# The gate product and the diagonal of each expert row, made on ScalarE instead of VectorE

## What was changed

Behind each gelu, ScalarE multiplies the gelu of the row with its gate (in place, one column) and then makes the diagonal from `dup` with that product as its scale. VectorE's instruction, which did both in one, is gone, and with it VectorE's waits for the gelu and for a free diagonal. ScalarE waits for the gates of a round ahead of its first row. A semaphore counts the gated values.

```diff
-    s_dot, s_gelu, s_diag, s_val = sem("acts_made"), sem("gelu_made"), sem("diag_made"), sem("rows_added")
+    s_dot, s_gelu, s_gated, s_diag, s_val = sem("acts_made"), sem("gelu_made"), sem("gelu_gated"), sem("diag_made"), sem("rows_added")
...
                     act.wait_ge(s_dot, j + 1)
                     A(gel[:, j:j + 1], acts[:, j:j + 1], ACT.Gelu).then_inc(s_gelu, 1)
+                    if i == 0:
+                        act.wait_ge(s_gate, 2 * r + 2)
+                    act.wait_ge(s_gelu, j + 1)
+                    A(gel[:, j:j + 1], gel[:, j:j + 1], ACT.Copy, scale=gate[:, j:j + 1]).then_inc(s_gated, 1)
+                    if j >= DIAGS:
+                        act.wait_ge(s_val, j - DIAGS + 1)
+                    act.wait_ge(s_gated, j + 1)
+                    A(diag[j % DIAGS][:], dup[:], ACT.Copy, scale=gel[:, j:j + 1]).then_inc(s_diag, 1)
...
                 V_.scalar_tensor_tensor(out=u, in0=u, scalar=1.0, in1=XF[:], op0=ALU.mult, op1=ALU.mult,
                                         accum_out=acts[:, j:j + 1]).then_inc(s_dot, 1)
-                if j >= DIAGS:
-                    dve.wait_ge(s_val, j - DIAGS + 1)
-                dve.wait_ge(s_gelu, j + 1)
-                V_.tensor_scalar(diag[j % DIAGS][:], dup[:], gel[:, j:j + 1], gate[:, j:j + 1], ALU.mult, ALU.mult)\
-                    .then_inc(s_diag, 1)
```

## The program it belongs to

```python
qh = (xb @ w_q).reshape(PEER_BLOCK, PEER_HEADS, 2, PEER_DK // 2)
sc = jnp.einsum('thpd,hpnd->thpn', qh, subkeys).astype(jnp.float32)
s1, i1 = lax.top_k(sc[:, :, 0], PEER_TOPK)
s2, i2 = lax.top_k(sc[:, :, 1], PEER_TOPK)
comb = (s1[..., :, None] + s2[..., None, :]).reshape(PEER_BLOCK, PEER_HEADS, PEER_TOPK * PEER_TOPK)
top, pos = lax.top_k(comb, PEER_TOPK)
e = (jnp.take_along_axis(i1, pos // PEER_TOPK, axis=-1) * N_KEYS
     + jnp.take_along_axis(i2, pos % PEER_TOPK, axis=-1))
gate = jax.nn.softmax(top, axis=-1)
act = jnp.einsum('thkd,td->thk', u_tab[e], xb).astype(jnp.float32)
hid = (gate * jax.nn.gelu(act, approximate=False)).astype(xb.dtype)
return jnp.einsum('thk,thkd->td', hid, v_tab[e])
```

## Where the time went without the edit

| | |
|---|---|
| time, median of 3 runs | 407.1 us (405.01 to 407.6) |
| profiled execution, span of the slowest core | 403.9 us (cores 398.4 to 403.9 us) |
| TensorE matmul busy | 313.4 us, 78% |
| VectorE busy | 269.1 us, 67% |
| ScalarE busy | 140.4 us, 35% |
| GpSimd busy | 151.0 us, 37% |
| DMA read | 103.96 MB, 258 GB/s over the span |
| steps of the experts (first and last dot product) | 179.5 to 377.6 us |

### One profiled run, no edit

One profiled execution on the slowest core, in us unless ns is written; L12 is line 12 of the kernel. 1 busy time (PEld: TensorE's weight loads), 2 busy tenths in 40 slices (PEclk: granted clock), 3 DMA queues, 4 the chain that ended last, 5 costly groups with the idle time before them and its releaser, 6 DMA issues.

```text
span 403.9 us, 4497 instructions; the slowest of 8 cores (398.4 to 403.9 us)
## 1 busy us (share of the span) xinstructions
PE 313.4 (78%) x1516; PEld 214.0 (53%) x1516; DVE 269.1 (67%) x677; ACT 140.4 (35%) x253; POOL 151.0 (37%) x115
## 2 busy tenths in 40 slices
PE   5898799999999659709936899368977676567793
PEld 4677589999999658605412245123542232222283
DVE  2643868874645953995498874988678876886314
ACT  4676177436444233700223012032210303430162
POOL 3403802623142840772353444633422344415003
PEclk9999899999999958957979899798998989999898
DMA  7999634444969935895996999989999999999300
GB/s 178 332 335 353 208 145 161 154 182 162 330 187 308 311 110 206 254 308 193 289 311 210 306 343 342 347 301 303 323 335 333 345 339 339 343 342 322 130 2 26
DMA packets 18405, 104.50 MB, mean 259 GB/s; under 512 B 2512, under 2 KB 3664, under 8 KB 6992
## 3 DMA queue, kind: packets, MB, share of 16 engines
q0 software_dynamic: 9504, 67.11, 50.1%
q1 hardware_dynamic: 8880, 37.12, 27.4%
HBM read 103.96 MB, written 0.26 MB: 258 GB/s over the span
## 4 chain that ended last, share of the span: by engine, by line
PE 41%; DVE 29%; DMA 16%; ACT 6%; issue 3%; SPq 3%; POOL 1%; DVEq 0%; ACTq 0%; POOLq 0%
PE bank L807 12%; DMA expert_row<-uv,expert 8%; DVE expert_row L1433 7%; DMA w_raw<-weights 5%; DVE diag L1438 5%; DVE hit L1411 4%; PE bank L570 4%; PE bank L558 4%; PE bank L559 4%; PE bank L560 4%; PE bank L571 4%; DMA expert_row<-uv,last_expert_parts 2%; PE bank L581 2%; ACT gelu L1054 2%; DVE gate L1422 1%
## 5 line engine op out<-in xcount | busy, mean ns | idle before, releaser
L807 PE MATMUL bank<-expert_row,diag 128*128 128x512 f32 x256 | 135.2, 667 | 65.4 <-DVE diag L1438 63.1
L807 PEld LDWEIGHTS bank<-expert_row,diag 128*128 128x128 f32 x256 | 49.3, 208 | 141.9 <-issue 138.7
L516 POOL DMA_INDIRECT expert_row<-uv,expert x62 | 66.9, 1080 | 126.3 <-PE bank L807 109.9
L1433 DVE SCALAR_TENSOR_TENSOR expert_row<-expert_row,xf 128x1024 f32<-128x1024 f32 x64 | 78.2, 1222 | 13.6 <-DMA expert_row<-uv,expert 12.2
L476 POOL TENSOR_TENSOR w_low<-w_raw,w_high 128x2048 fp32r<-128x2048 f32 x9 | 43.7, 4851 | 76.9 <-ACT w_high L874 76.9
L1054 ACT ACTIVATE gelu<-acts 128x1 f32<-128x1 f32 x64 | 12.9, 202 | 137.9 <-DVE expert_row L1433 137.8
L1438 DVE TENSOR_SCALAR diag<-dup,gelu,gate 128x128 f32<-128x128 f32 x64 | 32.9, 514 | 34.1 <-ACT gelu L1054 33.4
L874 ACT ACTIVATE w_high<-w_raw 128x2048 fp32r<-128x2048 f32 x18 | 34.2, 1907 | 11.7 <-PE bank L560 8.8
L558 PE MATMUL bank<-w_high,xg_t_high 128*128 128x256 f32 x128 | 36.7, 287 | 0.0
L559 PE MATMUL bank<-w_low,xg_t_high 128*128 128x256 f32 x128 | 36.2, 283 | 0.0
L560 PE MATMUL bank<-w_high,xg_t_low 128*128 128x256 f32 x128 | 36.2, 283 | 0.0
(11 more groups left out here) (250 smaller groups left out, 518.0 us busy)
## 6 DMA issues: line engine op xcount, KB each, us to landing
w_raw<-weights SPq DMA_DIRECT2D x20, 1024.0 KB, 8.9
x_t<-x_t SPq DMA_DIRECT2D x8, 256.0 KB, 7.4
x_rows<-x SPq DMA_DIRECT2D x4, 512.0 KB, 16.1
w_raw_row<-weights SPq DMA_DIRECT2D x2, 1024.0 KB, 7.7
w_raw_mixed<-weights SPq DMA_DIRECT2D x2, 1024.0 KB, 4.8
w_raw<-weights SPq DMA_DIRECT2D x4, 256.0 KB, 7.1
w_ple<-w_ple SPq DMA_DIRECT2D x2, 512.0 KB, 5.2
keys_t<-keys_t SPq DMA_DIRECT2D x1, 1024.0 KB, 4.9
```

What stands on the lines that cost most here:

```text
L516: nc.gpsimd.indirect_dma_start(row[j % RING][:], None, ins["uv"], bass.IndirectOffsetOnAxis(ap=expert[:, j:j + 1], axis=0)).then_inc(s_row ...
L807: last = mm(acc[half][:], diag[j % DIAGS][:], row[j % RING][:, D + half * SEQ:D + (half + 1) * SEQ], start=False, stop=(j == PAIRS - 1))
L1433: V_.scalar_tensor_tensor(out=u, in0=u, scalar=1.0, in1=XF[:], op0=ALU.mult, op1=ALU.mult, accum_out=acts[:, j:j + 1]).then_inc(s_dot, 1)
```

## On the chip

New time over old: 1.0065, so slower.

| | before | changed |
|---|---|---|
| time, median of 20 runs each | 407.07 us (405.01 to 409.6) | 409.52 us (406.15 to 412.63) |
| ratio to before | 1 | 1.0065 (95% interval 1.0046 to 1.0084) |
| ScalarE busy (profile) | 140.4 us | 185.0 us |
| VectorE busy (profile) | 269.1 us | 249.9 us |

The change makes the kernel slower by 0.65%, about 2.5 us. The ratio compares the fast runs of both kernels, so it is not exactly that of the two medians. In the profile of the changed kernel the slowest core is core 6, which enters the stage of the experts 5 us later than core 1 did before, ahead of every changed instruction. Readings of single moments are therefore taken from core 0 in both, where the first dot product starts at 180.7 us either way; where a figure is called a median of the eight cores it is that, and rows of a page are those of its slowest core.

A forecast was written before the change was run, and what follows sets the result against it. The DMA engines were taken to bound the kernel, streaming 64 expert rows through six buffers. Of 15.4 us lost transfer, 4 and 2.5 us would be won: 407.1 - 6.5 = 400.6 us, range 394 to 406.5.

The forecast's parts named there:

- the 6.5 us of gain: Expert-row stream: 4 us won in slices 18 to 22 and 2.5 us in slices 26 to 28, moving the end.
- A row gets about 0.2 us later: Gelu to diagonal: two ScalarE instructions, 0.49 us, and two hand-offs replace one hand-off and VectorE's 0.51 us.
- Which six buffers hide where the DMA is full: Expert-row ring: its six buffers hide each row's delay of about 0.2 us where the DMA is full.
- the two weak places: Expert-row stream: slices 18 to 22 and 26 to 28 fall below 345 GB/s, losing 12.2 and 3.2 us of transfer.
- Of 15.4 us I expect 4 in the first place and 2.5 in the second: Slices 18 to 22 and 26 to 28: of 15.4 us lost transfer, the freed VectorE wins back 4 and 2.5 us.
- The 3 us for each swap of tables around the exponential: Slices 18 to 22: VectorE held behind two 1.28 us table loads; freeing it brings about 3 us per swap.
- such a diagonal, of 4.08 us in the second place: Slices 26 to 28: the chain runs over a 4.08 us VectorE diagonal; moving it brings 3.5 us.
- The strongest way to the other side: Diagonals queue behind ScalarE's weight copies and table loads, buffers free later, weak places widen some 4 us: 411 us.
- The 0.07: Whole kernel: chance 0.07 for slower, beside 0.64 for faster by over 1% and 0.29 for within 1%.
- Copy should not swap tables: ScalarE's added instructions: Copy causes no table swap, as copies already stand between the gelus.
- The rival theory: From the experiments: VectorE's running ahead pulls rows 7 and 8 apart, so TensorE drops its clock; no chance given.

## Looking back

### Why the prediction was wrong

It forecast 400.6 us with 394 to 406.5, faster by 6.5 us. The kernel took 409.52 us, 1.0065 of before (1.0046 to 1.0084), slower by about 2.5 us. Two things came together: the 6.5 us of gain did not exist, and the new path cost some 2 us.

The main cause of the slowdown is the longer way of each row from its gelu to its diagonal. It was 0.66 us for the median row and is 1.02 us. With the gate product left out of the changed kernel the way was 0.70 us and the time 408.33 us, 1.0014 of before (0.9991 to 1.0038): about 0.5 of the 0.65 points went with that one instruction. Adding only the gate product on ScalarE to the kernel before, with the diagonal still on VectorE, took 413.77 us, 1.0146 (1.0115 to 1.0178): there the way was 0.92 us and VectorE waited it out. The remaining 0.1 to 0.2 points are not told apart from nothing.

Step by step:

- "A row gets about 0.2 us later": the terms of this sum were mis-sized. ScalarE's two instructions were put at 202 and 290 ns and measured 294 ns (gate product) and 402 ns (diagonal), 0.20 us more together. VectorE's diagonal was put at its mean of 0.51 us, which holds two that took 4.1 us beside GpSimd's work; the median is 0.35 us. The second hand-off, within ScalarE, cost almost nothing: the two together take 0.12 us, the one before took 0.11 us. So the median row is later by 0.36 us. As a mean over the rows the 0.2 us came true (0.83 to 1.02 us), but by luck: errors in opposite directions. The 202 ns row is a gelu without a scale from memory, while both new instructions read their scale per partition. The Trainium skill, "ScalarE: Activation LUTs", section "What ACT_TABLE_LOAD costs", puts an activation with immediate scale and bias at 186 ns plus 0.833 ns a column, and 93 ns more for each per-partition operand. By that the estimate is 280 and 386 ns, and the trace (294 and 402 ns) agrees within about 5%.
- "Which six buffers hide where the DMA is full": nothing more was lost where the transfers were full, but the rows of the two weak places, the stretches in which the DMA rate falls off around the index searches of rounds 1 and 2, are not hidden. In them dot product 8 came 1.0 us later and diagonal 8 1.4 us later than before (medians of the eight cores, from the first dot product), and row 14 was issued 2.9 us later. The issue of row 18 had caught up (48.4 against 48.6 us), the data had not: by 50 us 12.64 MB had been moved instead of 13.16, by 125 us 36.78 instead of 37.68. The full stretch behind kept that gap, and the last dot product was 2.3 us later.
- "Of 15.4 us I expect 4 in the first place and 2.5 in the second": this step failed outright, and with it the forecast. It took idle transfers beside a busy VectorE for VectorE's doing. VectorE did get free: its 33.3 us of waiting for the gelu on core 0 went to zero. The time went into waits for the next row (12.9 to 58.0 us) and for TensorE's scores (2.5 to 11.1 us). With the way to the diagonal nearly as short as before, the freed VectorE was worth nothing (1.0014). The 3 us for each swap of tables around the exponential did not come either: those loads stand in ScalarE's order ahead of the gelu of row 10 in both kernels, and its diagonal ended at 41.2 us instead of 39.8, and at 39.9 without the gate product.
- What the weak places were made of: in good part, two subtractions of 4.5 to 4.7 us on GpSimd. One of them held VectorE's diagonal of row 7 for 4.10 us before. In the changed kernel it holds a step of VectorE's search for 5 us, and row 13 is issued right behind it. The prediction saw such a diagonal, of 4.08 us in the second place, and counted it as removable by moving the diagonal. With those two pieces cut, the kernel before took 398.92 us, 0.9839 (0.9816 to 0.9862), and the changed one 400.34 us, 0.9861 (0.9843 to 0.9879). So 6 to 8 us hung on them, in either kernel, and the change reached none of it. Even without them the changed kernel was not the faster one; the freed VectorE and the longer way are not told apart there.
- The standstill itself looks like an exclusion between VectorE and GpSimd. Before, the held diagonal ends at 209.21 us on core 0, just behind GpSimd's subtraction (209.13). In the changed kernel a group of seven search steps of at most 16 columns ends at 210.87 us, just behind GpSimd's subtraction (210.69). The Trainium skill, "SBUF — State Buffer", section "Who interferes with whom", says that a VectorE instruction with two inputs in SBUF contends with a GpSimd one that reads SBUF, over a port pair that they share under an exclusive lock. The trace of the search steps agrees: seven of them take 5.60 us beside the subtraction and 0.72 us without it.
- The strongest way to the other side named the place rightly: diagonals in order on ScalarE, rows freed later, weak places wider, 411 us. It was over in size, 4 us of widening where the kernel lost 2.5. The 0.07 stood for slower by over 1%, which did not happen; the outcome is in the 0.29 for within 1%, on the side that was not expected. It laid the blame on weight copies and table loads. Without the gate product the diagonals stood behind the same copies and loads, at 1.0014, so the rows' own longer way sufficed.
- "Copy should not swap tables" was right: ScalarE has as many table loads behind the gelu line as before, four. Its added work is 44.6 us (140.4 to 185.0), not 31, for the same reason as in the first point.
- The rival theory, that running ahead harms by sending TensorE to its lower clock between rows 7 and 8, does not hold. In the changed kernel the products of row 8 did take 3.75 us on every core, against 1.97 to 2.73 us before; without the gate product they took 3.65 to 3.75 us as well, and the time was 1.0014. Making VectorE wait again in the changed kernel took 423.1 us, 1.0371 (1.0339 to 1.0403), so running ahead is worth 3 points once the way is long. It only pays back what the longer way would otherwise cost. Filling TensorE's gap there with products by zeros brought row 8 back to the full clock on four of eight cores and took 410.18 us, 1.0056 (1.0032 to 1.0080), not told apart from 1.0065.

### What to carry to other kernels

Before taking work off a busy engine, ask what each of its idle stretches will become: here the wait for the gelu became a wait for rows and scores that came no sooner. Where a ring feeds a stream, count the way of one item through all engines first, and price moved instructions by a row with the same kinds of operands, not only the same size, and the replaced one by its median where single ones are held. A single instruction in the trace that takes ten times its usual length points at another engine; if the work is moved away, that engine can hold the next instruction instead, as it did here.

### What the runs showed of the hardware

- GpSimd's issue of an indirect DMA took 0.94 us as a rule. Where it began 0.1 to 0.9 us into one of VectorE's dot products (two SBUF inputs, 1.22 us) it took 1.15 to 1.93 us and ended 0.81 to 0.84 us behind that dot product: 207 issues on eight cores, before and after the change. An issue that began together with the dot product took 0.94 us in most cases. In the changed kernel one issue starts at 204.35 us, in a dot product that ends at 205.35, and takes 1.81 us. It was not hidden: the 4.5 us subtraction behind it on GpSimd started at 206.18, when it had ended.
- TensorE stood still from 23.4 to 25.9 us after the first dot product on core 0 of the changed kernel, and its granted clock was at half (1.2 GHz) from 25.8 to 29.2 us; it stood still from 29.5 to 33.9 us, and the clock was at half from 32.6 to 39.4 us. Row 8, begun at 33.9 us, took 3.75 us instead of 2.0 before. That hardly reached the end: with the gate product left out, row 8 took 3.65 to 3.75 us too and the kernel took 1.0014 of before.
